# A hybrid attention/GLA block on one core: a sixth weight slot dropped, loads and hidden stores re-ordered, four sums moved to GpSimd

## The chip, the core and the metric

The kernel runs on one core of a Trainium2 chip. The time is the device time of one execution, in microseconds (us). Five engines take part, each with its own in-order queue: TensorE (PE) multiplies, with its weight loads listed as PEld; VectorE (DVE), ScalarE (ACT) and GpSimd (POOL) do elementwise work; SyncE (SP) only issues DMA transfers. They meet through semaphores: an instruction that waits holds up everything behind it on its engine.

## The reference

One transformer layer on a 512 x 2048 residual stream in float32. The part that the change touches is the dense squared-ReLU MLP and the modulation of its output:

```python
def squared_relu_mlp(h, w_mlp_in, w_mlp_out):
    return jnp.square(jax.nn.relu(h @ w_mlp_in)) @ w_mlp_out
...
        mod = (c_act @ w_ada[i] + b_ada[i])[:, None, :]
        shift_m, scale_m, gate_m, shift_f, scale_f, gate_f = jnp.split(mod, N_MOD, axis=-1)
...
        h = rmsnorm(x, g_pre_mlp[i]) * (1.0 + scale_f) + shift_f
        y = squared_relu_mlp(h, w_mlp_in[i], w_mlp_out[i])
        x = x + gate_f * rmsnorm(y, g_post_mlp[i])
```

`w_mlp_in` is 2048 x 8192 (64 MB), `w_mlp_out` 8192 x 2048. Before the MLP stands the token mixer (attention and GLA heads), which the change leaves alone.

## The kernel before

Every float32 operand of a large matmul is split into a high part (`hi`, rounded to the fast format by ACT) and a low part (`lo = raw - hi`, by DVE), and each product is three matmuls (lines 972 to 974): hi x hi, lo x hi, hi x lo. The split of a weight tile takes one ACT and one DVE instruction and then a buffer that PE must have finished with.

The input half of the MLP makes 16 blocks of 512 hidden columns. Blocks 0 and 1 are plain products (`first_mlp_in`, `mlp_in`, weights in four quarters `MM_O` each, split by `split_hi_mlp` and `split_lo_mlp`). Blocks 2 to 15 use Strassen's scheme in Winograd's form with seven products instead of eight, in 28 *units* (two to a block, `u` even and odd). A unit has seven steps on PE, in the order P1, P7, P6, P2, P5, P4, P3; a step is 24 matmuls of 128 x 256. Each unit needs:

- four quarters of weights, 512 KB each, loaded by SP: A11, A21, A22, A12 (`load_quarter`, line 687). They land in slots `sw_raw0` to `sw_raw5`, given by `SW_SLOT`;
- four sums of quarters on DVE: `sum_1` (A21 + A22, into a slot SUM, line 2771), `sum_3` (line 2778), `sum_2` (2784), `sum_4` (2790). Sums 1 and 3 of the *next* unit are made at the end of a unit;
- seven splits: `split_hi_step` on ACT (1925) and `split_lo_step` on DVE (2800), through three rotating buffers, so a split of a step can't begin before PE has finished the step three before it;
- two additions in PSUM on DVE: `make_u3` (2807, before P5) and `make_c22` (2811, before P3: PE's step P3 waits for it, line 1401);
- in even units the finished block is squared and combined (`combine`, lines 2700 to 2707), in odd units its low parts are made (`hidden_lo`, 2714) and SP stores it to DRAM in two transfers of 1792 KB (`store_hidden`, 685). The next block's ReLU waits for both stores (`hid_out`).

Between these DVE accumulates the gate row `gate_f` from 64 items of 512 columns (`gf_step`, 2821; loads `load_gf`, 698), two to three in a unit.

The moving operands of P7, P6, P4 and P5 are sums of quarters of the activations, made once, in the time of `mlp_in(1)`: nine `x_sum` instructions (2736) and four `x_low` (2743), all on DVE. POOL has nothing to do from the end of the second RMSNorm to the second half of the MLP; its last instructions before are `x1_root`.

The order on every engine is the order in which the code is written. The next lines say what SP does in a unit, and DVE at its end:

## Time and profile before

| | us |
|---|---|
| median of 3 runs (lowest, highest) | 2192.52 (2190.53, 2195.51) |
| the profiled execution | 2195.51 |
| its span in the profile | 2193.7 |
| PE busy in it | 2124.6 (97%) |
| DVE busy | 1773.9 (81%) |
| ACT busy | 967.0 (44%) |
| POOL busy | 325.9 (15%) |

The profile has a page of totals and views of the trace behind it. Times in a view count from the span's start. In a timeline a row gives the start, the length, the engine and its line, what is written and read, how many instructions were merged, and in brackets how long the engine stood idle before and what it waited for. "issue" rows of SP (SPq) give when a transfer was issued, not how long it took. "128x1024" is partitions by elements.

### The profile page before, as it was taken

What the parts mean: (1) busy time and instruction counts of PE and PEld (TensorE: products, weight loads), DVE (VectorE), ACT (ScalarE), POOL (GpSimd) and SP (SyncE); (2) the same over time, 40 slices, a digit from 0 to 9 for tenths busy, and PEclk for the clock granted to TensorE, in tenths of its full rate; (3) what the DMA queues carried; (4) which work ended last, traced back from release to release, by engine and by line L of the source; (5) the groups of instructions that cost most, each with busy time, mean ns of one, the idle gap of its engine ahead of it and who ended that gap; (6) DMA issues with size and microseconds to landing.
All of it is one profiled execution on the core that took longest, in us unless ns stands there. A gap on an engine that the chain in (4) does not pass through costs nothing.

```text
span 2193.7 us, 31912 instructions
## 1 busy us (share of the span) xinstructions
PE 2124.6 (97%) x11815; PEld 1822.9 (83%) x11815; DVE 1773.9 (81%) x1966; ACT 967.0 (44%) x1222; POOL 325.9 (15%) x198
## 2 busy tenths in 40 slices
PE   6999999999999999999989999999999999999998
PEld 4688888777777888889989999999888888888886
DVE  7987677677887626797888888887889898898988
ACT  5353333442344225455545455445544434444443
POOL 1000000000000001000000000000035455453634
PEclk9999999999999999999999999999999999999999
DMA  9967647655544344447656765675374765566764
GB/s 362 354 218 237 211 152 244 204 171 162 170 140 143 134 174 153 158 141 243 194 188 208 239 221 183 209 247 183 125 251 149 245 219 192 173 241 240 248 214 169
DMA packets 320734, 444.74 MB, mean 203 GB/s; under 512 B 19853, under 2 KB 184017, under 8 KB 314969
## 3 DMA queue, kind: packets, MB, share of 16 engines
q1 hardware_dynamic: 320354, 442.87, 60.7%
q8 instruction: 87, 1.43, 0.3%
q14 instruction: 45, 0.37, 0.1%
q10 hardware_dynamic: 248, 0.08, 0.0%
HBM read 383.10 MB, written 59.79 MB: 202 GB/s over the span
## 4 chain that ended last, share of the span: by engine, by line
PE 77%; DVE 9%; DMA 6%; issue 3%; ACT 2%; DVEq 1%; SPq 1%; POOL 0%; POOLq 0%; ACTq 0%
PE pair L972 24%; PE pair L974 24%; PE pair L973 24%; DMA sw_raw<-in_w_mlp_in 4%; DVE sw_lo L2800 3%; DMA am_item<-in_w_ada 1%; PE pair L1195 1%; ACT sw_hi L1925 1%; PE pair L1079 1%; DVE sw_raw L2771 1%; PE pair L1053 1%; DMA hid_scratch<-hid_r 1%; DVE gg L2821 0%; SPq L755 0%; DMA v_raw<-in_w_mlp_out 0%
## 5 line engine op out<-in xcount | busy, mean ns | idle before, releaser
L972 PE MATMUL pair<-v_op,hid_r 128*128 128x512 f32 x896 | 349.2, 390 | 3.9 <-issue 1.9
L974 PE MATMUL pair<-v_op,hid_r 128*128 128x512 f32 x896 | 348.6, 389 | 0.0
L973 PE MATMUL pair<-v_op,hid_r 128*128 128x512 f32 x896 | 348.6, 389 | 0.0
L2896 DVE TENSOR_TENSOR v_op<-v_raw,v_op 128x1024 fp32r<-128x1024 f32 x192 | 295.5, 1561 | 59.0 <-ACT v_op L2058 58.0
L972 PE MATMUL pair<-in_hi,w_hi 128*128 128x512 f32 (+1 forms) x832 | 340.3, 409 | 0.0
L2058 ACT ACTIVATE v_op<-v_raw 128x1024 fp32r<-128x1024 f32 x192 | 203.2, 1060 | 278.0 <-PE pair L974 268.0
L974 PE MATMUL pair<-in_hi,w_lo 128*128 128x512 f32 (+1 forms) x832 | 322.3, 387 | 0.0
L973 PE MATMUL pair<-in_lo,w_hi 128*128 128x512 f32 (+1 forms) x832 | 321.2, 386 | 0.0
L2800 DVE TENSOR_TENSOR sw_lo<-sw_raw,sw_hi 128x1024 fp32r<-128x1024 f32 x196 | 238.1, 1219 | 83.9 <-ACT sw_hi L1925 83.4
L1925 ACT ACTIVATE sw_hi<-sw_raw 128x1024 fp32r<-128x1024 f32 x196 | 207.7, 1060 | 216.9 <-PE pair L974 154.8
L3151 POOL TENSOR_TENSOR v_sum<-v_raw,v_raw 128x512 f32<-128x512 f32 x60 | 149.2, 2515 | 997.7 <-DVE v_raw L2911 997.7
L972 PE MATMUL pair<-in_hi,sw_hi 128*128 128x256 f32 x896 | 258.8, 289 | 31.6 <-DVE pair L2811 28.3
L973 PE MATMUL pair<-in_lo,sw_hi 128*128 128x256 f32 x896 | 256.9, 287 | 0.0
L974 PE MATMUL pair<-in_hi,sw_lo 128*128 128x256 f32 x896 | 256.8, 287 | 0.0
L2103 DVE TENSOR_TENSOR w_lo<-w_raw,w_hi 128x1536 fp32r<-128x1536 f32 (+2 forms) x78 | 137.1, 1758 | 88.7 <-ACT w_hi L1477 88.2
L972 PEld LDWEIGHTS pair<-in_hi,sw_hi 128*128 128x128 f32 x896 | 175.3, 196 | 35.9 <-issue 34.7
L972 PEld LDWEIGHTS pair<-v_op,hid_r 128*128 128x128 f32 x896 | 168.2, 188 | 41.2 <-issue 5.8
L974 PEld LDWEIGHTS pair<-v_op,hid_r 128*128 128x128 f32 x896 | 168.2, 188 | 35.1
L973 PEld LDWEIGHTS pair<-v_op,hid_r 128*128 128x128 f32 x896 | 168.2, 188 | 34.7
L972 PE MATMUL pair<-t_hi,sw_hi 128*128 128x256 f32 x672 | 191.1, 284 | 4.8 <-ACT pair L1929 4.8
L1477 ACT ACTIVATE w_hi<-w_raw 128x1536 fp32r<-128x1536 f32 (+2 forms) x78 | 116.0, 1487 | 177.2 <-PE pair L974 165.2
L973 PE MATMUL pair<-t_lo,sw_hi 128*128 128x256 f32 x672 | 190.1, 283 | 0.0
(322 smaller groups left out, 4123.1 us busy)
## 6 DMA issues: line engine op xcount, KB each, us to landing
v_raw<-in_w_mlp_out SPq DMA_DIRECT2D x128, 512.0 KB, 5.1
sw_raw<-in_w_mlp_in SPq DMA_DIRECT2D x112, 512.0 KB, 5.1
hid_r<-hid_scratch SPq DMA_DIRECT2D x112, 512.0 KB, 6.4
hid_scratch<-hid_r SPq DMA_DIRECT2D x28, 1792.0 KB, 10.0
am_item<-in_w_ada SPq DMA_DIRECT2D x64, 512.0 KB, 8.6
af_item<-in_w_ada SPq DMA_DIRECT2D x64, 512.0 KB, 4.9
w_raw<-in_w_in SPq DMA_DIRECT2D x96, 256.0 KB, 3.4
w_raw<-in_w_in SPq DMA_DIRECT2D x160, 128.0 KB, 3.4
```

Of the source, the lines that this page charges most:

```text
L972: pe.matmul(dst, a[0], b[0], start=start, stop=False, skip_group_check=onto)
L973: pe.matmul(dst, a[0], b[1], start=False, stop=False, skip_group_check=onto)
L974: return pe.matmul(dst, a[1], b[0], start=False, stop=stop, skip_group_check=onto)
L1053: pe.matmul(BA[:, 0:(i + 1) * P], grp[:, q_tile, i * P:i * P + P], grp[:, k_tile, 0:(i + 1) * P], start=True, stop=True).then_inc(fox_qk, 1)
L1079: last = pe.matmul(BB[:, 0:P], prob_t[:, t * P:t * P + P], fv_tok[:, j // TB, t, :], start=(t == 0), stop=(t == i))
L1477: act.activation(view(w_hi[n]), view(w_raw[n]), ACT.Copy).then_inc(hi_done, 1)
L1925: act.activation(sw_hi[n % 3][:, :, :], sw_tile(u, SW_OPERAND[i])[:, :, :], ACT.Copy).then_inc(sw_hi_done, 1)
L2058: act.activation(v_op[i % 4][:, 0, :], raw_of(u, p)[:, h, :], ACT.Copy).then_inc(v_hi, 1)
L2103: dve.tensor_tensor(view(w_lo[n]), view(w_raw[n]), view(w_hi[n]).bitcast(F32), ALU.subtract)\
L2800: dve.tensor_tensor(sw_lo[n % 3][:, :, :], sw_tile(u, SW_OPERAND[i])[:, :, :], sw_hi[n % 3][:, :, :].bitcast(F32), ALU.subtract).then_inc( ...
L2896: dve.tensor_tensor(v_op[i % 4][:, 1, :], raw_of(u, p)[:, h, :], v_op[i % 4][:, 0, :].bitcast(F32), ALU.subtract).then_inc(v_lo, 1)
L3151: last = pool.tensor_tensor(v_sum[:, h, cols], v_raw[q[B22]][:, h, cols], v_raw[q[B11]][:, h, cols], ALU.add)
```

## The change

Part one, the slots. The sixth raw slot goes; in odd units A22 is loaded into slot 3, which held SUM of the even unit, and SUM goes into slot 2, which held A22. A slot that held SUM is free once the split of P5 is done, one that held A22 once that of P4 is. SP therefore loads A22 of the next unit behind a wait for the low split of P5 (it stood behind that of P7), and `sum_1` of the next unit moves ahead of `combine` and the split of P3. Part two, the stores: each half of the hidden block is issued on its own, the first behind the load of A11, the second behind that of A21. Part three, the gate row: 32 items of 1024 columns. Part four, the activation sums: six on DVE in another association, and four instructions on POOL, of which the last makes `t1_dif`.

```diff
         t1_raw = at("t1_raw", [P, XQ, HALF], R_G)
+        t1_dif = at("t1_dif", [P, XQ, HALF], R_G + 24 * KIB)
...
-        SW_RAW_AT = (0, 4, 8, 12, 32, 36)
-        sw_raw = [at(f"sw_raw{n}", [P, XQ, P], R_C + KIB * SW_RAW_AT[n]) for n in range(6)]
+        SW_RAW_AT = (0, 4, 8, 12, 32)
+        sw_raw = [at(f"sw_raw{n}", [P, XQ, P], R_C + KIB * SW_RAW_AT[n]) for n in range(5)]
...
-        gf_item = [at(f"gf_item{n}", [P, 512], R_B + (28 + 2 * n) * KIB) for n in range(2)]
+        gf_item = [at(f"gf_item{n}", [P, 1024], (R_C + 36 * KIB, R_B + 28 * KIB)[n]) for n in range(2)]
...
-        SW_SLOT = ((0, 1, 2, 3, 4), (1, 0, 5, 3, 4))
+        SW_SLOT = ((0, 1, 2, 3, 4), (1, 0, 3, 2, 4))
...
-        for g in range(4 * GF_ITEMS):
-            GF_AT[1 + 3 * g // 8].append(g)
-        GF_PART = {7: 0, 13: 1, 19: 2, 25: 3}
+        for g in range(2 * GF_ITEMS):
+            GF_AT[1 + 3 * (g // 4) + (0, 1, 1, 2)[g % 4]].append(g)
+        GF_PART = {13: 0, 15: 1, 25: 2, 26: 3}
...
                 sp.wait_ge(sw_lo_done, step_end(u, F_P7))
                 if following:
                     load_quarter(u + 1, A11)
-                    load_quarter(u + 1, A22)
...
-                for g in GF_AT[u][2:]:
-                    load_gf(g)
+                if stored:
+                    store_hidden(b - 1, 0)
                 if following:
+                    sp.wait_ge(sw_lo_done, step_end(u, F_P6))
+                    sp.wait_ge(sw_sum, SW_SUM_0 + sums_of(u, S_4))
+                    load_quarter(u + 1, A21)
+                if stored:
+                    store_hidden(b - 1, 1)
+                if following:
+                    sp.wait_ge(sw_lo_done, step_end(u, F_P5))
+                    load_quarter(u + 1, A22)
+                    for g in GF_AT[u + 1]:
+                        load_gf(g)
                     if u - 1 in GF_PART and GF_PART[u - 1] < 3:
                         load_g_post(GF_PART[u - 1] + 1)
-                    sp.wait_ge(sw_sum, SW_SUM_0 + sums_of(u, S_4))
-                    load_quarter(u + 1, A21)
-                    for g in GF_AT[u + 1][:2]:
-                        load_gf(g)
-                if stored:
-                    store_hidden(b - 1, 0)
-                    store_hidden(b - 1, 1)
-                if following:
                     sp.wait_ge(sw_lo_done, step_end(u, F_P3))
                     load_quarter(u + 1, A12)
...
             def x_sum(n):
-                t1, t2, t3, t4 = t1_raw[:, :, :], t2_raw[:, :, :], t3_raw[:, :, :], t4_raw[:, :, :]
-                dst, a, b, op = ((t3, B22_HI, B12_HI, ALU.subtract), (t3_dif[:, :, :], B22_LO, B12_LO, ALU.subtract),
-                                 (t3, t3, t3_dif[:, :, :], ALU.add),
-                                 (t2, t3, B11_HI, ALU.add), (t2, t2, B11_LO, ALU.add),
-                                 (t1, B22_HI, t2, ALU.subtract), (t1, t1, B22_LO, ALU.add),
-                                 (t4, B21_HI, t2, ALU.subtract), (t4, t4, B21_LO, ALU.add))[n]
+                dst, a, b, op = ((t1_raw, B12_HI, B11_HI, ALU.subtract), (t1_raw, t1_raw[:, :, :], t1_dif[:, :, :], ALU.add),
+                                 (t2_raw, B22_HI, t1_raw[:, :, :], ALU.subtract), (t2_raw, t2_raw[:, :, :], B22_LO, ALU.add),
+                                 (t4_raw, B21_HI, t2_raw[:, :, :], ALU.subtract), (t4_raw, t4_raw[:, :, :], B21_LO, ALU.add))[n]
                 if n == 0:
                     dve.wait_ge(mod_lo, KT + N_PIECES)
                     dve.wait_ge(x_tr, KT + N_PIECES)
-                    dve.wait_ge(w_used, M_MLP + 1)
-                else:
+                if n == 1:
+                    dve.wait_ge(xs_pool, XS_POOL_0 + 4)
+                if n:
                     dve.wait_ge(xs_raw, XS_RAW_0 + n)
...
+            x_sum(0)
             split_lo_mlp(MM_O)
-            x_sum(0)
             x_sum(1)
+            x_sum(2)
             split_lo_mlp(MM_O + 1)
-            x_sum(2)
             combine(0, slice(0, SEQ), squares_to(0)).then_inc(h_comb, 1)
...
                 split_lo_step(n0 + F_P4)
-                for g in GF_AT[u][2:]:
-                    gf_step(g)
+                if u + 1 < SUBS:
+                    sum_1(u + 1)
...
                 split_lo_step(n0 + F_P3)
                 if u + 1 < SUBS:
-                    sum_1(u + 1)
                     sum_3(u + 1)
...
+            pool.wait_ge(mod_lo, KT + N_PIECES)
+            pool.wait_ge(w_used, M_MLP + 1)
+            pool.wait_ge(x_tr, KT + N_PIECES)
+            left, right = slice(0, HALF), slice(HALF, SEQ)
+            b12_lo = in_lo[:, 0:XQ, right].bitcast(F32)
+            pool.tensor_tensor(t3_raw[:, :, :], in_hi[:, XQ:KT, right].bitcast(F32), in_hi[:, 0:XQ, right].bitcast(F32),
+                               ALU.subtract).then_inc(xs_pool, 1)
+            pool.tensor_tensor(t3_dif[:, :, :], in_lo[:, XQ:KT, right].bitcast(F32), b12_lo, ALU.subtract).then_inc(xs_pool, 1)
+            pool.wait_ge(xs_pool, XS_POOL_0 + 2)
+            pool.tensor_tensor(t3_raw[:, :, :], t3_raw[:, :, :], t3_dif[:, :, :], ALU.add).then_inc(xs_pool, 1)
+            pool.tensor_tensor(t1_dif[:, :, :], b12_lo, in_lo[:, 0:XQ, left].bitcast(F32), ALU.subtract).then_inc(xs_pool, 1)
```

ACT's waits follow the new numbering of the sums (`t3_hi` waits for the third of POOL's, `t2_hi` for the fourth `x_sum`).

SP's queue in unit 1 (odd), from the load of A11 of unit 2 (`sw_raw0`) to that of A12 (`sw_raw4`), before and then now. `sw_raw2` is A22, `sw_raw1` is A21, `hid_scratch` the store, in halves:

```order
L691 DMA sw_raw0_169<-in_w_mlp_in 128x8x128
L691 DMA sw_raw2_171<-in_w_mlp_in 128x8x128
L698 DMA gf_item0_181<-in_w_ada 128x512
L691 DMA sw_raw1_170<-in_w_mlp_in 128x8x128
L698 DMA gf_item1_182<-in_w_ada 128x512
L698 DMA gf_item0_181<-in_w_ada 128x512
L685 DMA hid_scratch<-hid_r0_59 128x3584 x2
L691 DMA sw_raw4_173<-in_w_mlp_in 128x8x128
```

```order
L693 DMA sw_raw0_170<-in_w_mlp_in 128x8x128
L687 DMA hid_scratch<-hid_r0_59 128x3584
L693 DMA sw_raw1_171<-in_w_mlp_in 128x8x128
L687 DMA hid_scratch<-hid_r0_59 128x3584
L693 DMA sw_raw2_172<-in_w_mlp_in 128x8x128
L700 DMA gf_item1_182<-in_w_ada 128x1024
L700 DMA gf_item0_181<-in_w_ada 128x1024
L693 DMA sw_raw4_174<-in_w_mlp_in 128x8x128
```

A22's load has gone from the second place to behind both halves of the store, and the store's halves now stand on either side of A21.

DVE at the end of unit 2 (even), from the low split of P4 (first row) to `make_c22` (last row), before and then now. A22 of unit 3 is `sw_raw5` before and `sw_raw3` now. The four `hid_f0` rows are `combine`; the next row is the split of P3; the sums write `sw_raw3` and `sw_raw0` before, `sw_raw2` and `sw_raw0` now:

```order
L2800 TENSOR_TENSOR sw_lo1_179<-sw_raw2_171,sw_hi1_176 128x1024
L2821 SCALAR_TENSOR_TENSOR gg_183<-gf_item1_182,c_act_196,gg_183 128x512
L2700 SCALAR_TENSOR_TENSOR hid_f0_57<-hid_f0_57 128x512
L2703 TENSOR_TENSOR hid_f0_57<-hid_f0_57 128x512
L2705 SCALAR_TENSOR_TENSOR hid_f0_57<-hid_f0_57 128x512
L2707 TENSOR_TENSOR hid_f0_57<-hid_f0_57 128x512
L2800 TENSOR_TENSOR sw_lo2_180<-sw_raw4_173,sw_hi2_177 128x1024
L2771 TENSOR_TENSOR sw_raw3_172<-sw_raw0_169,sw_raw5_174 128x1024
L2778 TENSOR_TENSOR sw_raw0_169<-sw_raw1_170,sw_raw0_169 128x1024
L2811 TENSOR_TENSOR pair3<-pair2,p7_sb_189 128x256
```

```order
L2798 TENSOR_TENSOR sw_lo1_179<-sw_raw2_172,sw_hi1_176 128x1024
L2769 TENSOR_TENSOR sw_raw2_172<-sw_raw0_170,sw_raw3_173 128x1024
L2703 SCALAR_TENSOR_TENSOR hid_f0_57<-hid_f0_57 128x512
L2706 TENSOR_TENSOR hid_f0_57<-hid_f0_57 128x512
L2708 SCALAR_TENSOR_TENSOR hid_f0_57<-hid_f0_57 128x512
L2710 TENSOR_TENSOR hid_f0_57<-hid_f0_57 128x512
L2798 TENSOR_TENSOR sw_lo2_180<-sw_raw4_174,sw_hi2_177 128x1024
L2776 TENSOR_TENSOR sw_raw0_170<-sw_raw1_171,sw_raw0_170 128x1024
L2809 TENSOR_TENSOR pair3<-pair2,p7_sb_189 128x256
```

`sum_1` (the addition) now comes right behind the split of P4, ahead of `combine`; the gate-row item there is gone to another place.

DVE at the start of the activation sums, before and then now; `w_lo1` and `w_lo0` are the low splits of the first two quarters of block 1:

```order
L2623 TENSOR_TENSOR in_lo_50<-in_tmp_51,in_hi_49 128x512 x2
L2111 TENSOR_TENSOR w_lo1_79<-w_raw0_74,w_hi1_77 128x2048
L2736 TENSOR_TENSOR t3_raw_163<-in_hi_49 128x2048
L2736 TENSOR_TENSOR t3_dif_162<-in_lo_50 128x2048
L2111 TENSOR_TENSOR w_lo0_78<-w_raw1_75,w_hi0_76 128x2048
L2736 TENSOR_TENSOR t3_raw_163<-t3_raw_163,t3_dif_162 128x2048
L2700 SCALAR_TENSOR_TENSOR hid_f0_57<-hid_f0_57 128x512
```

```order
L2626 TENSOR_TENSOR in_lo_50<-in_tmp_51,in_hi_49 128x512 x2
L2737 TENSOR_TENSOR t1_raw_158<-in_hi_49 128x2048
L2114 TENSOR_TENSOR w_lo1_79<-w_raw0_74,w_hi1_77 128x2048
L2737 TENSOR_TENSOR t1_raw_158<-t1_raw_158,t1_dif_159 128x2048
L2737 TENSOR_TENSOR t2_raw_160<-in_hi_49,t1_raw_158 128x2048
L2114 TENSOR_TENSOR w_lo0_78<-w_raw1_75,w_hi0_76 128x2048
```

The second quarter's split now stands behind two sums that take in `t1_dif`, which POOL makes as the last of its four new instructions (here between the RMSNorm roots and its first instruction of the MLP's second half):

```order
L3103 TENSOR_TENSOR rstd<-ms,neg_half 128x1 x2
L3141 TENSOR_TENSOR t_raw<-in_hi 128x2048
L3143 TENSOR_TENSOR t_dif<-in_lo 128x2048
L3145 TENSOR_TENSOR t_raw<-t_raw,t_dif 128x2048
L3146 TENSOR_TENSOR t_dif<-in_lo 128x2048
L3159 TENSOR_TENSOR v_sum<-v_raw_67,v_raw_69 128x512 x4
```

## Rows read from the trace of the kernel before

**Rows 1.** All engines by stretch: Strassen units, then one stretch with stores under way:
```profile
945.00:1560.00 615.00, 578.64 (x4688) 572.45 (x4688) 522.47 (x524) 326.18 (x351) 0.00 (x0) 0.99 0.63 204
1029.00:1037.00 8.00, 8.00 (x69) 8.00 (x69) 7.44 (x9) 3.19 (x3) 0.00 (x0) 1.00 0.99 411
```
**Rows 2.** PE's waits, 925 to 1570: us in total, times, longest:
```profile
PE pair L972 <- DVE pair L2811: 28.3, 14, 2.5
PE pair L972 <- ACT pair L1929: 4.8, 6, 1.6
```
**Rows 3.** PE's timeline: first matmul of P3 in units 2, 3 and 10:
```profile
1011.87 0.36 PE L972 MATMUL pair<-in_hi,sw_hi 128*128 128x256 f32 x1 [2.49 <-DVE pair L2811]
...
1032.18 0.28 PE L972 MATMUL pair<-in_hi,sw_hi 128*128 128x256 f32 x1
...
1189.56 0.36 PE L972 MATMUL pair<-in_hi,sw_hi 128*128 128x256 f32 x1 [1.73 <-DVE pair L2811]
```
**Rows 4.** DVE's timeline at the end of unit 3 (odd):
```profile
1023.88 1.22 DVE L2800 TENSOR_TENSOR sw_lo<-sw_raw,sw_hi 128x1024 fp32r<-128x1024 f32 x1
...
1027.78 1.23 DVE L2800 TENSOR_TENSOR sw_lo<-sw_raw,sw_hi 128x1024 fp32r<-128x1024 f32 x1 [1.21 <-ACT sw_hi L1925]
...
1031.38 0.42 DVE L2811 TENSOR_TENSOR pair<-pair,p_sb 128x256 f32<-128x256 f32 x1
```
**Rows 5.** SP's issues in unit 3, and the pair of stores in unit 5:
```profile
1017.60 6.10 SPq L691 DMA_DIRECT2D sw_raw<-in_w_mlp_in  x3
...
1023.33 0.37 SPq L691 DMA_DIRECT2D sw_raw<-in_w_mlp_in  x1
...
1024.84 0.91 SPq L685 DMA_DIRECT2D hid_scratch<-hid_r  x2
...
1071.44 0.91 SPq L685 DMA_DIRECT2D hid_scratch<-hid_r  x2
```
**Rows 6.** The chain of waits at unit 5's A12 load; landing times of all 112 loads:
```profile
1073.28 13.03 DMA sw_raw<-in_w_mlp_in
...
DMA to landing us min/median/max: 3.9/5.1/13.8
```
**Rows 7.** DVE's timeline at the end of unit 10 (even):
```profile
1179.01 1.21 DVE L2800 TENSOR_TENSOR sw_lo<-sw_raw,sw_hi 128x1024 fp32r<-128x1024 f32 x1
...
1182.28 0.68 DVE L2700 SCALAR_TENSOR_TENSOR hid_f<-hid_f 128x512 f32<-128x512 f32 x1
...
1185.02 1.22 DVE L2800 TENSOR_TENSOR sw_lo<-sw_raw,sw_hi 128x1024 fp32r<-128x1024 f32 x1
```
**Rows 8.** PE alone by stretch: us, busy (count), granted clock, DMA share, GB/s:
```profile
1010.00:1054.00 44.00, 40.63 (x336) 1.00 0.66 213
1054.00:1099.00 45.00, 42.33 (x336) 0.96 0.64 204
```
**Rows 9.** DVE's timeline at the start of the activation sums:
```profile
895.86 1.47 DVE L2623 TENSOR_TENSOR in_lo<-in_tmp,in_hi 128x512 fp32r<-128x512 f32 x2
898.45 2.29 DVE L2111 TENSOR_TENSOR w_lo<-w_raw,w_hi 128x2048 fp32r<-128x2048 f32 x1 [1.11 <-ACT w_hi L1486]
900.66 2.28 DVE L2736 TENSOR_TENSOR t_raw<-in_hi 128x2048 f32<-128x2048 f32 x1
```
**Rows 10.** All engines over block 1, whose quarters are four equal parts:
```profile
903.00:946.60 43.60, 43.60 (x194) 36.02 (x193) 40.97 (x24) 17.59 (x15) 0.00 (x0) 1.00 0.51 169
```
**Rows 11.** POOL's timeline beside DVE's, and a DVE pair with POOL idle:
```profile
1611.42 2.28 POOL L3151 TENSOR_TENSOR v_sum<-v_raw,v_raw 128x512 f32<-128x512 f32 x1
1613.66 3.36 POOL L3151 TENSOR_TENSOR v_sum<-v_raw,v_raw 128x512 f32<-128x512 f32 x1
...
1609.08 3.46 DVE L2896 TENSOR_TENSOR v_op<-v_raw,v_op 128x1024 fp32r<-128x1024 f32 x2
...
1613.59 2.28 DVE L2905 TENSOR_TENSOR v_raw<-v_raw,v_raw 128x2048 f32<-128x2048 f32 x1
...
1016.35 2.35 DVE L2800 TENSOR_TENSOR sw_lo<-sw_raw,sw_hi 128x1024 fp32r<-128x1024 f32 x2
```

40 lines of the change are left out of this document (19 added, 21 removed).

## The prediction

> **What bounds the kernel now.** I read the page's totals first: PE is busy 97% of the span, so only what keeps PE waiting, or lets it run slower, can change the time. The change touches the Strassen units and the block before them, so I read the busy times of that stretch next: 615.0 us with PE busy 578.64, so 36.4 us without a matmul in flight, while DVE is busy 85% and DMA 63% [rows 1]. PE's waits say on whom: 28.3 of them stand before step P3, waiting for `make_c22` on DVE, 14 times, and 4.8 for a copy of ACT [rows 2]. The 14 are the even units; odd ones start P3 without a bracket, as unit 3 does at 1032.18 [rows 3]. So in odd units PE has no wait at P3, and in even ones 2.0 us. All that DVE does between the split of P5 and `make_c22` lies on the path, since `make_c22` stands last.
>
> The clock takes a further part: the stretch with the wait at 1011.87 kept 1.00, the next, just as long a pair of units, shows 0.96 [rows 8]. Four per cent of 45 us at a granted half means 8% of the time at half speed, 3.6 us, or about 1.8 us lost. Five stretches of this kind would be 9 us; I count that as a guess from this pair.
>
> **A22's load, the large term.** Its slot is now that of SUM, so SP issues it when the low split of P5 is done, and `sum_1` of the next unit, which needs it, stands behind the split of P4 and ahead of `combine` and the split of P3. Before, A22 was issued behind P7's split (1017.60 in unit 3, first of the three merged there is A11 [rows 5]) and `sum_1` came last, at about 1028.9: 11 us between. What is queued behind `sum_1` on DVE is the chain for PE: split of P3, `sum_3`, `make_c22`.
>
> Odd units, with the times of unit 3. P5's split ends at 1023.88 + 1.22 = 1025.1 [rows 4]; there A22 is issued. Ahead of it in SP's queue are A21 (issued 1023.3 [rows 5]) and, directly behind that, the second half of the store: 0.52 + 1.84 MB, and A22 itself 0.52, in all 2.88 MB. At the 411 GB/s of the stretch with stores [rows 1] this takes 7.0 us from 1023.3. A lone load of 0.52 MB lands after 3.9 [rows 6], of which 1.3 is its bytes at that rate, so 2.6 is fixed: landing at 1032.9. The other price comes from unit 5: two halves issued at 1071.44 [rows 5], A12 at 1073.28 lands 13.03 later, at 1086.31 [rows 6], so 4.19 MB took 14.9 us, 12.3 without the fixed part. By that 2.88 MB take 8.4 and A22 lands at 1034.3; if the first half of the store (with A11, 2.36 MB from 1017.6 [rows 5], 6.9 us) isn't through by 1023.3, 1.2 us later. From the landing to the end of `make_c22` DVE needs what split of P3, `sum_1`, `sum_3` and `make_c22` took in a row: 1027.78 to 1031.80, 4.0 us [rows 4]. PE wanted P3 at 1032.18 [rows 3]. The wait is 4.7 to 6.1 us, up to 7.3 with the first half in the way. I take 5.5, near the unit that shows such a queue. There are 13 odd units with a successor: 72 us, where there were none.
>
> Even units, with the times of unit 10. No store is under way. P5's split ends at 1180.22; A22 lands 3.9 (fastest) to 5.1 (median) later [rows 6], at 1184.1 to 1185.3. Then `sum_1`, `combine` (1182.28 to 1185.02, 2.7 us [rows 7]) and the rest, 4.0: `make_c22` ends at 1190.9 to 1192.1. PE was free at 1189.56 - 1.73 = 1187.83 [rows 3]. The wait is 3.0 to 4.2; it can't be below the 2.0 of before, since no work leaves the chain but a gate item of 0.7. I take 3.0, as the queue is empty then: 14 times, 42 us.
>
> **The stores.** The first half starts up to 7 us earlier (behind A11 at 1017.6 and not at 1024.84 [rows 5]), so A12 of the next unit, 13.03 us on its way before [rows 6], is no longer late and the ReLUs don't wait. That takes away ACT's 4.8 and part of what made DVE late; it is worth at most what PE waited for before, 36.4, and I have already set that whole sum against the new waits. Stage: 72 + 42 - 36 = +78 us.
>
> **The gate row.** 32 items of 1024 columns for 64 of 512: DVE saves a fixed part per item, some microseconds in 600, hidden now behind DVE's waits for A22. Nothing; if that cover went, below 10 us of gain. The bytes are the same, and the items' waits are for steps one or two units back.
>
> **The activation sums.** DVE's `x_sum(1)` waits for POOL's fourth instruction, and the low split of block 1's second quarter is queued behind it. POOL's four run over 2048 elements; the trace has only 512. There POOL's instructions follow each other at 2.2 to 2.3 us beside DVE instructions of 1.1, and one takes 3.36 beside a DVE instruction of 2.28 [rows 11]; DVE's pair of splits needs 3.46 beside POOL and 2.35 alone [rows 11]. So they take turns, and POOL's own part is 3.36 - 2.28 = 1.1 for 512, 4.4 for 2048. Both are released when the last low part is made, at 895.86 + 1.47 = 897.3 [rows 9]. Four of POOL (17.6), with `x_sum(0)` and the first quarter's split between them (2 x 2.2 [rows 9]), end at 919.3; `x_sum(1)`, `x_sum(2)` and the second quarter's split (6.6) at 925.9. PE starts block 1 at 903.1 and each quarter takes 43.6 / 4 = 10.9 [rows 10], so it wants that split at 914.0: a wait of 12 us. Bounds: 7.5 if DVE's two cost POOL nothing; 26 if 2.28 for 512 were POOL's own pace (4 x 9.1, then 6.6, end at 940.3). I take 12, as the 3.36 row fits it alone. What comes after is in time: the third quarter's split would end near 935, wanted at 936.8. The three sums that DVE is rid of are worth nothing here, as PE had no wait there in the stretch of [rows 10].
>
> The Trainium skill, "SBUF — State Buffer", section "Who interferes with whom", has it that a DVE instruction with two SBUF inputs and a GpSimd instruction reading SBUF exclude each other for whole instructions; the taking of turns in [rows 11] agrees. "GPSIMD Engine Reference", section 3.1, gives 4497 ns for a two-input instruction of 2048 elements alone; by it the end would be 919.7, the wait 12.4.
>
> **The clock.** New long waits, 13 of 5.5 us and one of 12: before, waits of 2 us were followed by a lower clock in some cases. Between 0 and 27 x 1.8 = 49; I take 9 more cases than before, 16 us less what falls into waits: 10.
>
> **Sum.** 2195.5 of the profiled execution + 78 + 12 + 10 = 2295.5. The median of the runs is 3.0 below that execution, so 2292. Own range, from the low ends of the waits (4.7 x 13 + 2.0 x 14 = 89, +53; 7.5; clock 0) to the high ends (7.3 x 13 + 4.2 x 14 = 154, +117; 12; 25): 2253 to 2347.
>
> **The rivals.**
> - A22 isn't held up by the store, because the sixteen DMA engines let later, smaller transfers through. For it: nothing in the queue orders them. Against: A12's 13.03 behind the stores against 5.1 in the median. Odd units then wait 1025.1 + 5.1 + 4.0 - 1032.2 = 2.0: 26 + 42 - 36 + 12 = +44: 2236. Chance 0.08.
> - POOL is slow by itself, 26 us in place of 12: 2306. For it: hardly a row below 2.2. Against: the 3.36. Chance 0.10.
> - Faster. The early stores take away the lateness that makes even units wait, DVE runs ahead, and A22 comes in time. Gain 36.4 and the 9 of the clock, less 12: 2159. It decides from the point where A22 lands within 1032.18 - 4.0 - 1025.1 = 3.1 us of its issue in odd units, and 1187.8 - 6.7 - 1180.2 = 0.9 in even ones. Against: no load landed in under 3.9; and the split of P5 can't run ahead, since its buffer is PE's until P7 is done. Chance 0.04.
> - The change does nothing that shows, gain and loss within 0.2%: 2192. Chance 0.02.
>
> The forecast has 0.76. Slower by over 0.2% (4 us, about what a measurement of this kernel can tell from none): 0.76 + 0.08 + 0.10 = 0.94; faster 0.04; same 0.02. The range for 8 in 10 is 2236, where the first rival lies, to 2335.
>
> **What would show it.** In the profile after: `make_c22` as the releaser of PE some 27 times with over 100 us in total, waits near 5.5 in odd and 3 in even units; DVE's `sum_1` with idle time ended by the DMA of `sw_raw` 27 times; A22 landing some 8 to 10 us after its issue in odd units and 4 to 5 in even ones. In block 1 one wait of about 12 us at the second quarter, four POOL instructions at 4.4 us with pauses of 2.2, and `x_sum(1)` idle until POOL. No ReLU waiting for the store. It is wrong if `sum_1` starts without idle time, or if PE waits for `make_c22` no longer than before.

## The result, and the profile after

The changed kernel takes 2344.41 us (median of 4 runs, 2339.22 to 2344.59) against 2192.43 (2190.53 to 2195.51): 1.0686 times as long, 95% interval 1.0667 to 1.0705. The profiled execution took 2344.8 us, its span is 2343.0. The forecast was 2292 with a range to 2335: the direction was right, but the loss of 152 us is half as large again as the forecast 100.

The page of the changed kernel: busy time by engine, the granted clock in 40 slices, and the chain that ended last by engine:

```profile
PE 2174.4 (93%) x11815; PEld 1873.3 (80%) x11815; DVE 1772.4 (76%) x1931; ACT 968.8 (41%) x1222; POOL 348.4 (15%) x202
...
PEclk9999999999999999988888889888899999999999
...
PE 73%; DMA 9%; DVE 9%; issue 4%; ACT 2%; POOL 1%; DVEq 1%; SPq 0%; POOLq 0%; ACTq 0%
```

PE is busy 50 us *longer* (2124.6 before) with the same 11815 matmuls. A wait adds no busy time, so the matmuls themselves take longer, and the clock that was granted is lower: in the Strassen stage most slices show 8 and not 9. PE's waits from 900 to 1735 (us in total, times, longest):

```profile
PE pair L975 <- DVE pair L2809: 126.0, 27, 6.9
PE pair L975 <- DVE w_lo L2114: 9.4, 1, 9.4
PE pair L975 <- ACT w_hi L1489: 3.1, 1, 3.1
```

`make_c22` (now line 2809) holds PE up in 27 units, for 126.0 us, where it was 28.3 in 14 [rows 2]; the copy of ACT that cost 4.8 is gone. Ahead of `make_c22` in DVE's queue stands `sum_1` (line 2769), and DVE was idle before it 27 times, waiting for a quarter of the weights:

```profile
  DMA sw_raw<-in_w_mlp_in: 147.5, 27
```

Unit 3, to be laid beside [rows 3 to 5]. PE's timeline around the start of P3:

```profile
1061.83 0.28 PE L977 MATMUL pair<-t_hi,sw_lo 128*128 128x256 f32 x1
1067.37 0.55 PE L975 MATMUL pair<-in_hi,sw_hi 128*128 128x256 f32 x1 [5.25 <-DVE pair L2809]
1067.72 0.41 PE L976 MATMUL pair<-in_lo,sw_hi 128*128 128x256 f32 x1
1067.93 0.41 PE L977 MATMUL pair<-in_hi,sw_lo 128*128 128x256 f32 x1
```

DVE's timeline, from the split of P4 to `make_c22`:

```profile
1054.67 1.23 DVE L2798 TENSOR_TENSOR sw_lo<-sw_raw,sw_hi 128x1024 fp32r<-128x1024 f32 x1 [0.72 <-ACT sw_hi L1928]
1063.38 1.23 DVE L2769 TENSOR_TENSOR sw_raw<-sw_raw,sw_raw 128x1024 f32<-128x1024 f32 x1 [7.48 <-DMA sw_raw<-in_w_mlp_in]
1064.53 1.22 DVE L2798 TENSOR_TENSOR sw_lo<-sw_raw,sw_hi 128x1024 fp32r<-128x1024 f32 x1
...
1066.80 0.42 DVE L2809 TENSOR_TENSOR pair<-pair,p_sb 128x256 f32<-128x256 f32 x1
```

SP's issues (half a store, A21, half a store, A22, a gate item):

```profile
1045.95 0.58 SPq L687 DMA_DIRECT2D hid_scratch<-hid_r  x1
1051.82 0.37 SPq L693 DMA_DIRECT2D sw_raw<-in_w_mlp_in  x1
1052.23 0.61 SPq L687 DMA_DIRECT2D hid_scratch<-hid_r  x1
1053.25 0.37 SPq L693 DMA_DIRECT2D sw_raw<-in_w_mlp_in  x1
1053.66 3.24 SPq L700 DMA_DIRECT2D gf_item<-in_w_ada  x1
```

A22 is issued at 1053.25, when P5's split is done, and is in at 1063.38, 10.1 us later. P3's split does not use A22; it is late because it stands in the queue behind `sum_1`. When PE starts at 1067.37, its matmuls come 0.21 us apart and not 0.12. PE by stretch: busy (count), granted clock, DMA share, GB/s:

```profile
961.00:1731.00 770.00, 643.85 (x4780) 0.89 0.50 168
1067.00:1069.00 2.00, 1.64 (x8) 0.50 0.87 248
1069.00:1071.00 2.00, 2.00 (x11) 0.50 0.08 18
1073.00:1076.00 3.00, 3.00 (x27) 1.00 0.61 175
```

Behind the idle stretch PE runs at a granted 0.50, the lower level of 1.2 GHz, until about 1072, and then at 2.4 GHz again. The Trainium skill, "TensorE: Matmul & The Clock Gate", Part 1, lists a cold state of the array at 1.2 GHz and a warm one at 2.4 GHz. The granted 0.50 and 1.00 agree with it, and so do the spacings of 0.21 and 0.12 us, nearly a factor of two.

The transition into block 1, on POOL, then on DVE, then on PE:

```profile
897.39 6.70 POOL L3141 TENSOR_TENSOR t_raw<-in_hi 128x2048 f32<-128x2048 f32 x1 [35.22 <-DVE in_lo L2626]
904.05 6.68 POOL L3143 TENSOR_TENSOR t_dif<-in_lo 128x2048 f32<-128x2048 f32 x1
910.80 4.60 POOL L3145 TENSOR_TENSOR t_raw<-t_raw,t_dif 128x2048 f32<-128x2048 f32 x1
915.37 4.55 POOL L3146 TENSOR_TENSOR t_dif<-in_lo 128x2048 f32<-128x2048 f32 x1
```

```profile
899.56 6.68 DVE L2114 TENSOR_TENSOR w_lo<-w_raw,w_hi 128x2048 fp32r<-128x2048 f32 x1
919.95 2.29 DVE L2737 TENSOR_TENSOR t_raw<-t_raw,t_dif 128x2048 f32<-128x2048 f32 x1 [13.70 <-POOL t_dif L3146]
```

```profile
906.34 0.47 PE L975 MATMUL pair<-in_hi,w_hi 128*128 128x512 f32 x1 [3.06 <-ACT w_hi L1489]
926.91 0.77 PE L975 MATMUL pair<-in_hi,w_hi 128*128 128x512 f32 x1 [9.41 <-DVE w_lo L2114]
```

POOL ends at 919.9; the forecast was 919.3. Beside DVE an instruction of POOL takes 6.7 us, which is DVE's 2.28 more than 4.4; alone it takes 4.55 to 4.6. DVE's split, issued while POOL's first instruction ran, took 6.68 in place of 2.28. The Trainium skill, "SBUF — State Buffer", section "Who interferes with whom", says that the order of issue decides who is blocked. Here both were, one after the other, each for about the length of the other's instruction. PE's first wait, 3.06 us, is listed under ACT, but it ends 0.1 us after DVE's blocked split (899.56 + 6.68 = 906.24), while ACT's row ended at 905.7: POOL's instruction cost this one as well.

The Strassen stage of the kernels compared, from the first matmul of unit 0 to the last of unit 27, counted from the timelines. 4704 matmuls at 0.12 us are 564.5. "Waits" are PE's; "half clock" is the surplus over 0.12 of neighbouring matmuls 0.17 to 0.3 us apart:

| kernel | us | stage | waits | half clock |
|---|---|---|---|---|
| before | 2192.4 | 617.3 | 36.1 | 9.9 |
| changed | 2344.4 | 754.8 | 126.2 | 51.8 |
| e1, POOL sums alone, in the kernel before | 2208.5 | 615.3 | 31.9 | 12.9 |
| e12, early stores alone, in the kernel before | 2194.1 | 614.0 | 34.7 | 8.8 |
| e2, changed, A22 early in a sixth slot | 2217.7 | 624.6 | 38.0 | 15.5 |
| e4, changed, stores behind A22 | 2288.3 | 701.2 | 93.2 | 32.7 |
| e8, changed, sums late | 2259.5 | 668.1 | 75.5 | 20.6 |
| e14, changed, both | 2269.3 | 680.2 | 83.2 | 24.3 |
| e18, changed, sums late, P7's split first | 2228.0 | 636.5 | 45.5 | 19.0 |
| e6, before, `make_c22` first | 2187.0 | 613.7 | 34.0 | 5.3 |
| e15, and P7's split first | 2188.7 | 612.7 | 28.7 | 7.4 |
| e16, and early stores | 2151.3 | 576.0 | 4.0 | 2.1 |
| e17, e16 without `make_c22` first | 2165.7 | 588.2 | 17.2 | 2.1 |

The 149.3 us between the two profiled executions are: waits of the stage +90.1, half clock +41.9, the rest of the stage +5.4, the transition +15.5 (12.5 of waits, some 3 of half clock), behind the stage -3.7. Against the forecast's +78 of waits, 12 and 10 of clock, the clock is short by 32 us, the waits of the stage by 12, all else by 5.

### The profile page after: what moved, and what is told of

It is laid out like the page before. It is cut to its first block, busy times and chain, and to the rows that moved or that the text cites. A ratio compares the mean times of both kernels' runs of the same rounds, so it can differ in the third digit from the quotient of the medians.

```text
span 2343.0 us, 31846 instructions
## 1 busy us (share of the span) xinstructions
PE 2174.4 (93%) x11815; PEld 1873.3 (80%) x11815; DVE 1772.4 (76%) x1931; ACT 968.8 (41%) x1222; POOL 348.4 (15%) x202
## 4 chain that ended last, share of the span: by engine, by line
PE 73%; DMA 9%; DVE 9%; issue 4%; ACT 2%; POOL 1%; DVEq 1%; SPq 0%; POOLq 0%; ACTq 0%
PE pair L975 23%; PE pair L977 22%; PE pair L976 22%; DMA sw_raw<-in_w_mlp_in 9%; DVE sw_lo L2798 3%; DVE sw_raw L2776 1%; ACT sw_hi L1928 1%; PE pair L1198 1%; DVE sw_raw L2769 1%; PE pair L1082 1%; PE pair L1056 1%; DVEq L2707 1%; DVE hid_f L2708 0%; DVE pair L2809 0%; PE pair L1073 0%
## 5 line engine op out<-in xcount | busy, mean ns | idle before, releaser
L975 PE MATMUL pair<-in_hi,sw_hi 128*128 128x256 f32 x896 | 283.8, 317 | 126.2 <-DVE pair L2809 126.0
L975 PE MATMUL pair<-in_hi,w_hi 128*128 128x512 f32 (+1 forms) x832 | 341.6, 411 | 12.5 <-DVE w_lo L2114 9.4
L975 PEld LDWEIGHTS pair<-in_hi,sw_hi 128*128 128x128 f32 x896 | 199.4, 223 | 131.1 <-issue 130.7
L976 PE MATMUL pair<-in_lo,sw_hi 128*128 128x256 f32 x896 | 279.0, 311 | 0.0
L977 PE MATMUL pair<-in_hi,sw_lo 128*128 128x256 f32 x896 | 277.6, 310 | 0.0
L976 PEld LDWEIGHTS pair<-in_lo,sw_hi 128*128 128x128 f32 x896 | 199.6, 223 | 0.0
L977 PEld LDWEIGHTS pair<-in_hi,sw_lo 128*128 128x128 f32 x896 | 198.3, 221 | 0.0
L976 PEld LDWEIGHTS pair<-v_op,hid_r 128*128 128x128 f32 x896 | 168.2, 188 | 34.7
L975 PEld LDWEIGHTS pair<-in_hi,w_hi 128*128 128x128 f32 x832 | 157.2, 189 | 48.0 <-issue 15.0
```

The costliest lines, as they stand in the source:

```text
L975: pe.matmul(dst, a[0], b[0], start=start, stop=False, skip_group_check=onto)
L976: pe.matmul(dst, a[0], b[1], start=False, stop=False, skip_group_check=onto)
L977: return pe.matmul(dst, a[1], b[0], start=False, stop=stop, skip_group_check=onto)
```

## The experiments

**Part four alone (e1).** The kernel before with the four sums on POOL and the six on DVE.

> The kernel before with part four alone (four sums of the activations on POOL, six on DVE). Theory: in the changed kernel the transition cost 12.5 us of waits (3.1 for ACT's w_hi, 9.4 for DVE's w_lo) and some 3 us of matmuls at the lower clock behind them, and part four has nothing to do with what comes later. So the time is 2192.4 + 15.5 = 2208 (2204 to 2212), with the same two waits in block 1, and the Strassen stage takes 617 us from its first matmul as before. Rival one: three DVE instructions fewer and an earlier start of the splits give part of it back in the first units: below 2202. Rival two: part four disturbs the stage too, by POOL or by the order of the x_sum, and carries a good part of the 137 us that the stage lost: above 2220.

Measured 2208.45, ratio 1.0074 (1.0057 to 1.009). This is in the theory's range: the transition stands by itself, and the stage is no longer than before.

**A22 early in a sixth slot (e2).** The gate row goes back to items of 512 columns in this run, as the larger ones lie in the sixth slot's memory.

```diff
-        SW_SLOT = ((0, 1, 2, 3, 4), (1, 0, 3, 2, 4))
+        SW_SLOT = ((0, 1, 2, 3, 4), (1, 0, 5, 3, 4))
...
                     load_quarter(u + 1, A11)
+                    load_quarter(u + 1, A22)
...
                     sp.wait_ge(sw_lo_done, step_end(u, F_P5))
-                    load_quarter(u + 1, A22)
```

> The changed kernel with its sixth slot back, A22 issued behind P7's split again, and the gate row in items of 512 as before, because its larger items lie in the memory of the sixth slot. The early sum_1, the store's early halves and the POOL sums stay. Theory: all of the stage's loss comes from A22's landing between sum_1 and make_c22. With A22 early sum_1 does not wait, make_c22 is held up by no load, and what is left is the transition, 15 us, less what the early stores save (up to 5 us that PE waited for ACT): 2200 to 2210. The waits at P3 go back to 2 us in even units and to none in odd ones. Rival one: the place of sum_1 or of the stores' halves costs by itself (A21 behind a half of the store lands late): 2230 to 2290, with waits left in odd units. Rival two: the low clock of the stage is not a result of the waits: the granted clock stays near 0.9 and 40 us of the 152 stay, 2245.

Measured 2217.7 (1.0105, 1.0088 to 1.0122), 8 us above the theory's range and below rival one's. Of the 137 us that the stage lost 130 are back. So A22's late load is the cause, with one reservation: the gate row was put back in the same run. What that gives by itself was not measured; e9 below, which only moves the items, gained 9 us. The stage is 9 us longer than in e1, and this comes from the odd units, whose P3 now waits 1.2 us on average:

```profile
PE pair L975 <- DVE pair L2809: 36.1, 25, 2.7
```

These are 25 waits and not 14. DVE shows what is behind the new ones; the idle time before `sum_1`:

```profile
  DMA sw_raw<-in_w_mlp_in: 37.5, 16
```

It is there in all 13 odd units, 1.8 to 3.8 us each. A21 is the quarter issued last, behind the store's first half, so an early `sum_1` now meets a late A21. That this is the store's doing was not tested by itself.

**The store behind A22 (e4).**

```diff
                     load_quarter(u + 1, A11)
-                if stored:
-                    store_hidden(b - 1, 0)
...
                     load_quarter(u + 1, A22)
+                if stored:
+                    store_hidden(b - 1, 0)
+                    store_hidden(b - 1, 1)
+                if following:
```

> The changed kernel with both halves of the hidden store issued behind A22 in odd units. Theory: in odd units A22 comes late because it queues behind the store (the odd wait of 5.5 us against 4.0 in even units, where none is under way). With the store behind it A22 lands 4 to 5 us after its issue at the end of P5's split, and the odd wait falls by 3.5 us to 2.0: 13 x 3.5 = 45 us less. Waits so short are mostly followed by the full clock, 13 x 1.6 = 20 us more. The store of a block is later then, as in the kernel before, and the ReLUs wait for it again, 5 us. 2344 - 45 - 20 + 5 = 2284 (2275 to 2300). Rival: the store does not hold A22 up; what makes odd units wait is the later step of their chain, so the odd waits stay near 5 us and the time near 2344 (2335 to 2350).

Measured 2288.3 (1.0432, 1.0414 to 1.0449), in the theory's range. The waits, 945 to 1735, show that it came about a little otherwise:

```profile
PE pair L975 <- DVE pair L2809: 55.2, 26, 5.0
PE pair L975 <- ACT sw_hi L1928: 20.6, 6, 3.9
PE pair L975 <- DVE sw_lo L2798: 14.5, 11, 3.9
```

P3's waits fell by 71 us, more than the 45 expected, and 35 came up elsewhere, nearly all at P7 of the next even unit. The row that names ACT is to be read with care: ACT and DVE end there within 0.1 us of each other, and DVE's timeline has the cause:

```profile
1065.32 1.28 DVE L2819 SCALAR_TENSOR_TENSOR gg<-gf_item,c_act,gg 128x1024 f32<-128x1024 f32 x1 [5.03 <-DMA gf_item<-in_w_ada]
1066.52 3.49 DVE L2798 TENSOR_TENSOR sw_lo<-sw_raw,sw_hi 128x1024 fp32r<-128x1024 f32 x3
```

The gate item, issued behind the store now, is late, and P7's low split stands behind its use. DVE is idle in this way 12 times, for 52.4 us, where in the changed kernel it never was. The store delays what is issued behind it.

**The sums late (e8).** All of the change, but `sum_1` and `sum_3` of unit u behind the split of its P1:

```diff
                 split_lo_step(n0 + F_P1)
+                if u:
+                    sum_1(u)
+                    sum_3(u)
                 sum_2(u)
```

> The changed kernel with all its parts (five slots, A22 behind P5's split, early stores, POOL sums), but with sum_1 and sum_3 of the next unit behind make_c22 and the low split of the next P1. Theory: what cost 126 us was not that A22 lands late but that sum_1, which waits for it, stands ahead of P3's split and of make_c22 in DVE's queue. Moved behind, the landing at about 1033 in unit 3 is followed by sum_1, sum_3, ACT's high part and the low split of P7, 1.2 + 1.2 + 1.1 + 1.2 = 4.7, ready at 1038; PE wants P7 at 1032.2 + 2 x 2.9 = 1038.0. The waits at P3 fall to 0.5 in even units and none in odd ones: 2344 - 126 - 42 = 2176, with up to 20 us of it kept by odd P7s: 2176 to 2200, faster than the kernel before or level with it. Rival: the wait moves to P7 nearly whole (sum_2 stands ahead of P7's low split, 1.2 more, and the store delays A22 beyond 1034): 13 waits of 2 to 3.5 us with the half clock behind, 2230 to 2260.

Measured 2259.5 (1.0306, 1.029 to 1.0322): the theory's mechanism gives 85 us back, but the number lies in the rival's range. P3 waits for nothing any more. P7 waits for its low split, mostly 1.72 us in odd units and 2.2 to 5.5 in even ones (A22 behind the store, then two sums, a high part, a third sum, a gate item, the low split).

**Both repairs (e14).**

> The changed kernel with both repairs tried alone so far: sum_1 and sum_3 of the next unit behind make_c22 and the split of the next P1, and both halves of the store behind A22. What is open is where the loss goes when the two causes are both taken away: with the sums late, odd units still waited 4.2 us for P7's low split (A22 behind the store), even ones 0 to 2.2; with the stores late, waits moved to A12 and the ReLUs. Theory: the two are the whole of the loss, so that the five slots themselves cost little: A22 lands 5 us after P5's split in every unit, P7's operand is 1.7 us late as it is in even units of the run with late sums: 2260 - 13 x 2.5 - 13 x 1.5 of clock = 2208 (2200 to 2218), level with part four alone. Rival: A12, which the store then delays to 9 us or more, stops P2's split of the next even unit for up to 3.9 us, as in the run with the stores alone late: 2235 to 2255.

Measured 2269.3 (1.0338, 1.0322 to 1.0354): it misses both ranges and is slower than e8 alone. PE's waits:

```profile
PE pair L975 <- ACT sw_hi L1928: 43.4, 9, 6.2
PE pair L975 <- DVE sw_lo L2798: 35.8, 16, 5.6
```

The row that names ACT misleads: the longest of these waits stand before P7, as at 1062.36, where P7's high part had been ready since 1054.8 and its low split ended at 1062.2. Ahead of that split DVE was idle, waiting for a gate item:

```profile
1059.79 1.28 DVE L2819 SCALAR_TENSOR_TENSOR gg<-gf_item,c_act,gg 128x1024 f32<-128x1024 f32 x1 [4.80 <-DMA gf_item<-in_w_ada]
```

This stands in 12 even units, 59.3 us in all. So by the trace it is neither the slots nor A12 (the rival) but the gate item behind the store, as in e4, and it cancels what the earlier A22 gave. The same order with the item behind P7's split and the store late, which would test it, was not run.

**P7's split first, on the changed slots (e18).** e8 with the gate item and `hidden_lo` behind P7's low split.

> The changed kernel with the sums of the next unit behind make_c22 and P1's split, and the first gate item and hidden_lo behind P7's low split. With the sums late alone the waits at P7 were 1.7 us from even to odd units and 3.4 to 5.5 from odd to even (2259 in all). Theory: a gate item of 1.28 us and a hidden_lo stood between ACT's high part and P7's low split; without them the short waits go (13 x 1.7 = 22) and the long ones shrink by 1.1 (14): 2259 - 36 = 2223 (2215 to 2230), which is what five slots cost at best in this order against 2151 with six. Rival: the work is only passed on to P6's split, 2245 to 2260.

Measured 2228.0 (1.0174, 1.0157 to 1.0191), in the theory's range. The stage is 19 us longer than that of the kernel before. Against e16 below, six slots with P7's split first, early stores and `make_c22` first, it is 60 us longer, which is nearer to what the five slots cost, though the two kernels differ in the place of the sums and in the gate row as well.

**Filling the wait, first try (e3).** Ahead of the wait for `c22_ready`:

```diff
+                    if i == F_P3 and u < SUBS - 2 and (26, 38)[m]:
+                        pe.wait_ge(h_relu, relus_to(b - 1))
+                        for _ in range((26, 38)[m]):
+                            pe.matmul(bank[4 * (1 - set_of(u)) + C_X][:, 0:HALF], in_hi[:, 0, 0:P], in_hi[:, 0, LEFT],
+                                      start=True, stop=True)
                     if i == F_P3:
                         pe.wait_ge(c22_ready, u + 1)
```

> The changed kernel with matmuls added whose result nobody reads: ahead of the wait for make_c22 PE runs 26 (even units) or 38 (odd ones) matmuls of 128x256 into a bank that is free then, 2.8 or 4.1 us at the full clock, in all units but the last two. They fill most of the wait, so PE is idle for 1 to 1.5 us and not for 4.0 or 5.5. Theory: in the changed kernel nearly every wait of 3 us or more is followed by some 17 to 20 matmuls at a granted half, worth 1.6 us each time, 42 us in the stage; they follow from PE's idleness. With the fill the waits end at the same time, the real matmuls behind them run at the full clock: 2344 - 35 to 42, 2302 to 2310, and a granted clock of 0.97 or more in the stage. Rival: the low clock comes from something else (the load of the whole stage, or of DVE and DMA), or the fill is too short of the wait's length: 2344 or, where the added matmuls outlast a short wait, up to 10 us more.

Measured 2388.4 (1.0886, 1.0868 to 1.0905), slower by 44 us: neither the theory nor the rival. PE's timeline shows why. The added matmuls stand behind P3's wait for its low split, and that split behind `sum_1`:

```profile
1063.81 0.28 PE L977 MATMUL pair<-t_hi,sw_lo 128*128 128x256 f32 x1
1068.68 7.25 PE L1406 MATMUL pair<-in_hi 128*128 128x256 f32 x38 [4.60 <-issue]
1075.77 0.28 PE L975 MATMUL pair<-in_hi,sw_hi 128*128 128x256 f32 x1
1075.89 0.28 PE L976 MATMUL pair<-in_lo,sw_hi 128*128 128x256 f32 x1
```

The run serves as a control all the same: the granted clock of this fill is 0.50 from 1068.7 to 1074.0, and 1.00 for the real matmuls from 1075.8. In the whole stage the real ones lost 1.8 us to the half clock, and not 51.8. Whatever comes first after the pause pays.

**Filling the wait, ahead of all of P3's waits (e5).** 24 and 36 matmuls.

> The changed kernel again with added matmuls whose result nobody reads, but now ahead of all of P3's waits, those for its splits too, 24 of 128x256 in even units (2.9 us at the full clock) and 36 in odd ones (4.3 us). In the earlier fill they stood behind the wait for P3's low split, which itself is queued behind sum_1, so PE stood idle all the same (86.5 us, 26 times) and the added matmuls came on top, many of them at a granted half, while the real ones behind them ran at the full clock. Now they start when P4 ends and PE is idle for only 1.1 to 1.2 us of the 4.0 and 5.5. Theory (idleness of PE sets the clock of the matmuls behind it): the stage's excess of 52 us for matmuls at half speed falls to 10 or less, the waits' ends stay where they are, 2344 - 42 = 2302 (2298 to 2310). Rival: the clock falls for another reason, and the time stays at 2344 or above.

Measured 2331.7 (1.0641, 1.0624 to 1.0658): 13 us back, not 42. The half clock of the real matmuls fell from 51.8 to 19.3, where 10 or less was expected, and the ends of the waits did not stay. Averages over units 1 to 25, counted from the end of P5's split: in even units `sum_1` starts 5.8 us later in both kernels and fill and wait are 3.9; in odd units it starts 10.9 later and not 10.2, and fill and wait are 7.0 and not 5.5. Thirteen times 1.5 us is 19 of the 33 gained. The odd units are bound by what their transfers take, so time won on PE ahead of them is lost again in them; that reading rests on these averages alone.

**Gate items behind A12 (e9).**

```diff
                     load_quarter(u + 1, A22)
-                    for g in GF_AT[u + 1]:
-                        load_gf(g)
...
                     load_quarter(u + 1, A12)
+                    for g in GF_AT[u + 1]:
+                        load_gf(g)
```

> The changed kernel with the items of the gate row issued behind A12 instead of directly behind A22, and used behind sum_4. In the changed kernel each even unit's sum_1 starts on average 5.7 us after the split of P5, not the 3.9 to 5.1 of a lone landing: 4.5 to 5.2 where one item of 0.5 MB follows A22 in the queue, 5.7 to 6.4 where two do. Theory: the items that are issued within 0.5 us behind A22 share its DMA engines and hold up its landing, by about 0.8 us for each; 40 us of waits would fall by 1.1 us in each even unit and in odd ones by as much: 27 x 0.8 to 1.1 = 22 to 30 us, the clock behind each wait unchanged as they stay over 2 us: 2344 - 25 = 2319 (2312 to 2328). Rival one: A22's landing in even units is late for another reason, and the time stays at 2340 to 2346. Rival two: the items land late for their own step and stop DVE ahead of P5's split: above 2346.

Measured 2335.8 (1.0654, 1.0638 to 1.0669): 9 us gained and not 25. A22 does land earlier, by 1.0 us in even and 1.3 in odd units, but the items' use behind `sum_4` puts P5's split, and so A22's issue, 0.9 us later against PE. That the items hold A22 up is confirmed; their price is known from these landing times alone.

**The early stores alone (e12).**

> The kernel before with part two alone: the first half of the hidden store behind A22, the second behind A21, six slots and everything else as before. Theory: as the prediction had it, the early stores take away PE's 4.8 us of waits for ACT's copy and part of what made DVE late, and hold up nothing that is needed, since A22 is already under way: 2192 - 5 to 8 = 2186. Rival: A21 lands behind the store's first half, and sum_1 with it: odd units get waits of 1 us at P3 as in the run with A22 early (12 us there): 2195 to 2210.

Measured 2194.1 (1.0014, 1.0003 to 1.0025): nothing gained, and 1 us below the rival's range. ACT's waits are gone, and `make_c22`'s are there 25 times:

```profile
PE pair L974 <- DVE pair L2813: 33.9, 25, 3.0
```

In even units they fell from 28.3 to 16.2 us, but odd units, which had none, now have 17.7. The rival expected a late A21 there. The timelines show another cause for most of it: in seven of these eleven units, with 15 of the 17.7 us, DVE was idle ahead of `make_c22` for the gate item that is issued behind the store's first half, as in unit 5:

```profile
1071.18 0.75 DVE L2823 SCALAR_TENSOR_TENSOR gg<-gf_item,c_act,gg 128x512 f32<-128x512 f32 x1 [3.48 <-DMA gf_item<-in_w_ada]
```

**`make_c22` first (e6).**

```diff
                 split_lo_step(n0 + F_P3)
+                make_c22(u)
                 if u + 1 < SUBS:
                     sum_1(u + 1)
                     sum_3(u + 1)
-                make_c22(u)
```

> The kernel before with one edit: DVE makes make_c22 ahead of sum_1 and sum_3 of the next unit instead of behind them. Theory: before, PE waits for make_c22 14 times, 2.0 us each, while its inputs (P5's result) have been there since P4 began; two sums of 1.2 us stand ahead of it. With it first P3 starts when its own low split is done: even waits 2.0 to 0.5, 14 x 1.5 = 21 us less, and most of the 10 us of matmuls at the lower clock go with them: 2192.4 - 21 - 7 = 2164 (2160 to 2172). Rival: DVE is the bound in even units, so the wait only moves to the next unit's P1 or P7, whose splits now come 0.4 and up to 1.5 us later against PE: 2185 to 2193.

Measured 2187.0 (0.9975, 0.9964 to 0.9987). The rival is right: the waits are 34.0 us, nearly as before, and now stand at the odd units' P7 (21.0 us, for its low split) and P1 (4.1) and at the even units' P6 (6.9, for ACT's copy). With the sums behind P1's split as well (e7) it is no better:

> The kernel before with make_c22 directly behind the split of P3, and with sum_1 and sum_3 of the next unit moved further back, behind the low split of its P1. Theory: DVE then makes first what PE needs first (P3's split, make_c22, P1's split), and the sums, which P7's operand needs 2.9 us later, after it. As with make_c22 ahead of the sums alone, 2164, or up to 5 us less since P1's split can't be late: 2158 to 2168. Rival: P7's operand (sum_3, then ACT's high part 1.06, then the low split 1.2) becomes late, since its chain is as long as P3 and P1 together leave room for: 14 waits of 1 to 2 us at P7, 2175 to 2195.

Measured 2191.0 (0.9992, 0.9983 to 1.0001), as the rival had it: P7 of the odd units waits up to 2.4 us, 28.0 in all.

**Taking gate items off DVE's tail (e10, e13).** Both runs keep `make_c22` first. With the second and third used ahead of P2's split:

> The kernel before with make_c22 ahead of the sums, and in even units the second and third item of the gate row used ahead of P2's split, where DVE stood idle for up to 5.7 us, and not in the tail of the unit. Theory: with make_c22 first the waits of before only moved to P7's split of the next unit (1.6 us each, 26.0 in all), so in even units DVE itself is the bound from sum_4 on, without a pause. The two items are 1.4 us of that stretch. Taken out, the 1.6 and 0.5 us waits go nearly all: 14 x 1.4 = 20 us, and 5 us of matmuls at half speed: 2187 - 23 = 2164 (2160 to 2170), the best so far. Rival: the third item has not landed by then (its load is issued behind P7's split), so DVE stops for it and P2's split is late: 2187 to 2200.

Measured 2208.6 (1.0074, 1.0061 to 1.0087), above even the rival's range. The mechanism is the rival's, as one row of DVE shows:

```profile
1046.19 0.75 DVE L2821 SCALAR_TENSOR_TENSOR gg<-gf_item,c_act,gg 128x512 f32<-128x512 f32 x1 [6.00 <-DMA gf_item<-in_w_ada]
```

With early stores in addition (e11) 2204.7 was measured, where 2158 was expected and 2164 to 2180 by the rival. With only the item that has landed moved (e13):

> The kernel before with make_c22 ahead of the sums, and with the 64 items of the gate row spread 3 to each odd unit and 2 to most even ones; in even units the second, whose load was issued in the unit before, is used ahead of P2's split. In the run with the gate items early it was the third that stopped DVE for 6 us, as its load is issued only behind P7's split; the second found its data. Theory: DVE is the bound of the even units from sum_4 on, so each 0.7 us taken from there shortens the waits at P3 and P7 (0.5 and 1.6 us) by as much: 0.7 for the second item and 0.7 in two of three units for the third, 1.2 us x 13 = 15 us off the 2187 of make_c22 first alone: 2172 (2168 to 2178). Rival: what DVE saves there it pays in odd units, or the second item's load holds up another: 2183 to 2192.

Measured 2187.3 (0.9965, 0.9951 to 0.9978), the rival again: P7's wait stays at 1.62 us in nearly every odd unit. DVE's work in the even unit's tail was not its cause, then. What is left is what stands between `make_c22` and P7's split, and e15 tests that.

**P7's split first (e15), then with the early stores (e16).** `make_c22` stays first in both.

```diff
-                for g in GF_AT[u][:1]:
-                    gf_step(g)
-                if m == 1:
-                    hidden_lo(b - 1, 0)
                 split_lo_step(n0 + F_P7)
+                for g in GF_AT[u][:1]:
+                    gf_step(g)
+                if m == 1:
+                    hidden_lo(b - 1, 0)
                 split_lo_step(n0 + F_P6)
```

> The kernel before with make_c22 ahead of the sums, and with the first gate item and the first hidden_lo moved from ahead of P7's low split to behind it. In both runs with make_c22 first the wait that was left at P7 of the odd units was 1.62 us each time, whatever was taken from the even unit's tail; what stands between make_c22 and P7's split is sum_1, sum_3, P1's split, sum_2, a gate item and hidden_lo, 8.3 us against the 5.8 that P3 and P1 take on PE. Theory: with the last two behind P7's split (2.5 us) the chain is 5.8 and the wait goes: 13 x 1.6 = 21 us off 2187, 2166 (2162 to 2172). Rival: the work is only passed on, to P6's or P2's split, or hidden_lo comes later and with it the store and the ReLUs that wait for it: 2180 to 2192.

Measured 2188.7 (0.9983, 0.9974 to 0.9992), in the rival's range. P7's waits are gone, and ACT's timeline shows the next in line:

```profile
995.31 1.02 ACT L1867 ACTIVATE hid_f<-pair 128x1024 f32<-128x1024 f32 x1 [4.35 <-DMA hid_scratch<-hid_r]
996.23 0.38 ACT L1929 ACTIVATE pair<-pair 128x256 f32<-128x256 f32 x1
999.28 1.06 ACT L1925 ACTIVATE sw_hi<-sw_raw 128x1024 fp32r<-128x1024 f32 x1 [2.68 <-DMA sw_raw<-in_w_mlp_in]
```

The ReLU waits for the store, the copy behind it holds PE up (14.2 us, 12 times), and A12, behind the store, comes late.

> The kernel with P7's split first, and with part two of the change added, the store's halves behind A22 and behind A21. Theory: with DVE's late tail out of the way the ReLUs' wait for the store is what is left to gain (6.9 us for ACT's copy in the run with make_c22 first); the stores alone brought nothing, as P3 waited anyway. Now 5 us less than with P7's split first: 2161 (2156 to 2168). Rival: the halves hold up A21 and sum_1 by as much as they give: 2164 to 2172.

Measured 2151.3 (0.9813, 0.9799 to 0.9826), better than the theory: 41 us faster than the kernel before. Part two of the change, worth nothing alone (e12), is worth 37 us here, once DVE's order no longer hides it. PE's waits from 940 on:

```profile
PE pair L974 <- DVE pair L2809: 2.7, 9, 0.3
PE pair L974 <- issue: 1.5, 4, 0.7
```

> The best kernel so far (make_c22 first, P7's split first, early stores) without its first edit: make_c22 stands behind sum_1 and sum_3 again. Theory: the three edits only pay together, since each wait that goes is followed at once by the next one in line; without the first, P3 of the even units waits for make_c22 as before, some 1.2 to 2.0 us in 14 units, with half of the waits followed by the half clock: 2151 + 14 x 1.6 + 7 x 1.5 = 2184 (2176 to 2190). Rival: with the ReLUs and hidden_lo out of the way DVE comes to the even units' tail earlier, so make_c22 is in time even behind the sums: 2151 to 2160, and the first edit is not needed.

Measured 2165.7 (0.9889, 0.9872 to 0.9905), between the theory and the rival: without its first edit the kernel loses 14 us, with `make_c22` holding P3 up for 16.4 in 15 places; the half clock stays at 2.1.

## Why the prediction was wrong, point by point

- **The clock, the step that failed.** "I take 9 more cases than before, 16 us less what falls into waits: 10." The mechanism was named, but its size was off by a factor of four: 41.9 us in the stage. What was mis-sized is the number of cases. Every one of the 27 waits at P3, 2.9 us and longer, is followed by half-speed matmuls, where of the 15 waits of before, 1.2 to 2.5 us long, 5 were: 22 more cases and not 9. I had carried the share of short waits over to waits twice as long. The price of a case, 1.8 us in the forecast, was right: 1.9 on average and up to 2.5. e3 and e5 show that the pause is the cause. The 6 us taken off for what falls into waits do not show in this account, since the waits were measured with the slow matmuls in place; but e5 shows that the two terms are not independent. The forecast named 49 as its upper bound for the clock and then used only 25 of it for the high end of the sum.
- **Even units, 3.0 us: too low, 3.9.** Fourteen of them give the 12 us by which the waits are short. The chain behind `sum_1` was right (6.6 against 6.7), and PE came 1.0 us later than in unit 10; but `sum_1` starts 5.8 us after P5's split, where I took the fastest landing, 3.9, because "the queue is empty then". It isn't: one or two gate items of 512 KB are issued within 0.5 us behind A22, and with them moved (e9) it starts 1.0 us earlier. The rest of the difference is that a load with nothing behind it takes 4.8 there on average, near the median of 5.1 [rows 6] and not the fastest. "The gate row: nothing" holds for DVE's time only.
- **Odd units, 5.5 us: the right number by two errors that cancel, so by luck.** The measured average is 5.5. A22 is in 10.2 us after P5's split and not 7.8 to 9.2, and PE is through with P4 8.7 after it and not 7.1. The latter since DVE makes P5's split earlier against PE: in two of three units DVE now stands idle ahead of it, before in one unit of 28. With most of the slow matmuls gone (e5) it is 7.9, and the waits are 7.0. That the store holds A22 up is shown by e4.
- **The whole of the waits** is +90 against +78.
- **The transition, 12 us: right in total**, 12.5 of waits in the trace and 16 us for the part alone (e1). The end of the second quarter's split was forecast at 925.9 and came at 926.8. The forecast had one wait there, though, and let POOL cost DVE's first split nothing; 3.1 of the 12.5 us stand ahead of the first quarter, at that split. The 3 us of half clock behind the 9.4 us wait were missing.
- **The stores:** ACT's waits went as forecast. That this brings nothing by itself (e12) fits the forecast, which gave it no term beyond the old waits.
- **The rivals.** The load that is not held up, POOL slow by itself, faster, and nothing: none occurred. Of "faster" the first half is true in part: with the early stores alone the even units' waits fall from 28.3 to 16.2 us (e12). It makes a kernel faster only with six slots and another order on DVE (e16).

## What to carry to other kernels

Where TensorE is the bound, price a new wait twice: its length, and the matmuls behind it at half speed. Take the second from the longest waits in the trace, and not from the share among short ones. Before a wait is added, ask what stands behind the waiting instruction: here a sum that was not urgent stood ahead of two instructions that were, and moving it and `sum_3` back was worth 85 us (e8). An edit that measures nothing alone can be worth 37 us when the wait that covered it is gone, so waits of like size in one place are to be removed one after the other before any of them is judged.

## What the runs showed of the hardware

- The pause sets the clock of whatever comes first behind it: 25 useless matmuls at a granted 0.50 from 1068.7 to 1074.0, the useful ones behind them at 1.00 (e3).
- Of the 13 pauses of 1.5 to 1.6 us in e6 none was followed by half-speed matmuls, of the 15 of 1.2 to 2.5 us in the kernel before 5, of the 27 of 2.9 us and more in the changed kernel all. Length alone does not decide it: in e10 one of 3.24 us was followed by a granted 1.00, and in e13 one of 1.78 by half-speed matmuls.
- POOL's two-input sum of 2048 elements takes 4.55 to 4.6 us alone and 6.7 beside DVE's; DVE's took 6.68 for 2.28 behind it. The Trainium skill, "GPSIMD Engine Reference", section 3.1, gives 4.5 us for it; the trace agrees.
- A load of 0.5 MB (A22) whose queue holds 3.7 MB of stores ahead of it is in 10.2 us after its release, and 5.8 without them. Loads of 0.5 to 1 MB issued within 0.5 us *behind* it hold it up as well, by 1.0 to 1.3 us (e9).
- In the profile a wait for several semaphores is listed under one engine; with two signals 0.1 us apart (e4, e14) that was not the one that mattered, and in the transition the listed engine had ended 0.6 us before PE started.
